# Second attention of a two-layer encoder: weight loads and low parts one at a time, late operand tiles in places of their own, and part of the third norm inside its last steps

## The chip, the cores and the metric

The kernel runs on one core of a Trainium2 chip. The metric is the device time of one execution in microseconds (us). All five engines work on one program and meet only at semaphores: TensorE (PE in the profile) multiplies, VectorE (DVE), ScalarE (ACT) and GpSimd (POOL) work elementwise, and SyncE (SP) issues most of the DMAs.

## The reference

Two layers over 1024 rows of 1024 values, all in float32. What matters here is the second layer's mixer and the norms around it:

```python
def odd_mixer(xn, w_in, w_out, sinks, rel_bias):
    q, k, v = jnp.split(xn @ w_in, [qw, qw + kw], axis=-1)     # 16 query heads, 2 key/value heads of 64
    out = swa_sink_attention(...)                              # keys: own chunk of 64 and the one before, a sink per head
    return out @ w_out

for i in range(DEPTH):
    xn = rms_norm(h, g[0]); mix = even_mixer(xn) if i % 2 == 0 else odd_mixer(xn)
    h = h + rms_norm(mix, g[1])
    f = sqrelu_mlp(rms_norm(h, g[2]))
    h = h + rms_norm(f, g[3])
```

In the kernel's count, "the third norm" is the pair around the second mixer's end: `rms_norm(mix, g[1])`, the sum with `h`, and `rms_norm(h, g[2])` of layer 1.

## The kernel before, in words

Every float32 product is done as three matmuls of split numbers (a high and a low part, high*high + high*low + low*high), so each weight tile needs a high part (ScalarE, `split_hi`) and a low part (`split_lo` on GpSimd, in the second attention `weight_low` on VectorE).

The second attention runs 32 steps g (`STEP1`): one step is four heads of one key/value head against one tile of 128 rows. In a step PE computes the next step's four logits (128x192), the values of the step before, the transposes of this step's exponentials (L2777) and of the inverse sums (L2787). VectorE takes the logits out of PSUM with the bias and the row minimum (L2313), takes the low parts of the transposed exponentials (L2321) and multiplies the values by the inverse sums (L2340). ScalarE does the high parts and the exponentials, GpSimd splits the output of each step, and SyncE writes it to `cat_scratch` ("spill").

Into the steps a "fill" is worked: a half row of the output projection (12 matmuls of 128x512: the first six ahead of the transposes, six behind). `FILL1` gives each step its fill k. Fills 32 to 47 multiply the first four tiles of the concatenated heads (T_O1 to T_O1+3 of the weights) for eight row tiles, fills 48 to 55 the last four (T_O1+4 to T_O1+7) for row tiles 0 to 3. Before, fills stand in steps 5 to 20 and 23 to 30. Each pair of fills needs a "unit tile" (`unit_tile`, 512 KB in two DMAs) that SyncE reads back from `cat_scratch` once the steps before it have been spilled; two buffers alternate. VectorE adds each fill into `acc` (`take_fill`).

Row tiles 4 to 7 of the last four weight tiles are done behind the attention, in `pe_out1`: tiles 4 and 5 from the two buffers of `unit_tile`, 6 and 7 from `late_units`. The third norm (`norm(3)` on ScalarE, `last_chunk_and_norm(3)` on VectorE) follows: squares of each row (L1366), square roots, product with the gains (L1923), sum with h (L1942), squares again, scaling (L1394), and then PE transposes the scaled rows (L578) and starts the MLP's first matmul. All engines execute their own instructions strictly in the written order, and so does the SyncE queue. The places that the change touches on SyncE and VectorE are, before:

```python
            if g == 1:                                         # SyncE, sp_attn1
                for n in range(T_O1 + 4, T_O1 + 8):
                    load_tile(sp, n, tile_src(n))
            if g in (22, 23):                                  # VectorE, dve_attn1, behind probs_low
                for n in range(T_O1 + 4 + 2 * (g - 22), T_O1 + 6 + 2 * (g - 22)):
                    weight_low(n)
```

In `pe_attn1` the fourth logits of a step wait until VectorE has taken the first (`l1_free`, n - 2), and the values wait for both low parts (`t1_free`).

## Time and profile before

| | |
|---|---|
| time, 3 runs | median 2552.21 us (2549.10 to 2555.14) |
| profiled execution | 2550.85 us, span 2548.8 us, mean granted clock 0.981 |
| busy | PE 2417.9 us (95%), DVE 1707.7 (67%), ACT 1183.6 (46%), POOL 1472.0 (58%) |
| chain that ended last | PE 80%, DVE 7%, ACT 5%, issue 3%, DMA 3%, POOL 2% |
| second attention | from about 1669 to 1863.5 us of the span |

Times in the rows are microseconds from the span's start unless they are marked ns. A row of a timeline is: start, duration, engine, line, operation, output <- inputs, shape, count, and in brackets how long the engine sat idle before it and who released it. "issue" as a releaser means that the profile shows nothing that the engine waited for. The transposes of the exponentials (L2777) serve as a clock of the steps: there is one group of them in each.

### The profile page before, as it was taken

What the parts mean: (1) busy time and instruction counts of PE and PEld (TensorE: products, weight loads), DVE (VectorE), ACT (ScalarE), POOL (GpSimd) and SP (SyncE); (2) the same over time, 40 slices, a digit from 0 to 9 for tenths busy, and PEclk for the clock granted to TensorE, in tenths of its full rate; (3) what the DMA queues carried; (4) which work ended last, traced back from release to release, by engine and by line L of the source; (5) the groups of instructions that cost most, each with busy time, mean ns of one, the idle gap of its engine ahead of it and who ended that gap; (6) DMA issues with size and microseconds to landing.
All of it is one profiled execution on the core that took longest, in us unless ns stands there. A gap on an engine that the chain in (4) does not pass through costs nothing.

```text
span 2548.8 us, 34095 instructions
## 1 busy us (share of the span) xinstructions
PE 2417.9 (95%) x11680; PEld 1989.2 (78%) x11680; DVE 1707.7 (67%) x2857; ACT 1183.6 (46%) x2025; POOL 1472.0 (58%) x815
## 2 busy tenths in 40 slices
PE   7899999898998999999999999979889999999997
PEld 5689888776776778888778887868777888778886
DVE  5469999667775486555666686157778656566676
ACT  5442533556664274444343335255566444434331
POOL 2111578645553149877778643346645878577961
PEclk9899999899999999999999999989999999999999
DMA  5390644733555624555645445655553554754343
GB/s 149 64 130 26 133 99 134 239 102 98 157 135 166 215 79 141 165 152 158 228 163 165 141 134 154 154 145 137 150 160 100 170 148 141 258 184 140 115 141 132
DMA packets 330517, 369.64 MB, mean 145 GB/s; under 512 B 14003, under 2 KB 229587, under 8 KB 328325
## 3 DMA queue, kind: packets, MB, share of 16 engines
q1 hardware_dynamic: 321748, 351.96, 47.3%
q10 hardware_dynamic: 8352, 15.21, 2.1%
q8 instruction: 83, 1.36, 0.2%
q0 software_dynamic: 272, 0.62, 0.1%
q14 instruction: 62, 0.50, 0.1%
HBM read 237.18 MB, written 130.55 MB: 144 GB/s over the span
## 4 chain that ended last, share of the span: by engine, by line
PE 80%; DVE 7%; ACT 5%; issue 3%; DMA 3%; POOL 2%; SPq 0%; DVEq 0%; ACTq 0%; POOLq 0%
PE ps L461 75%; PE ps L2703 2%; PE ps L2777 1%; DMA h_operand_raw<-h_operand_scratch 1%; ACT relu_scores L1532 1%; DVE masks L2093 1%; POOL w_split L416 1%; DVE acc L1923 1%; DVE probs_T L2262 1%; ACT junk L1366 1%; DVE logits L2227 1%; PE ps L2712 1%; PE ps L578 1%; DMA hidden<-cat_scratch 1%; PE ps L2787 0%
## 5 line engine op out<-in xcount | busy, mean ns | idle before, releaser
L461 PE MATMUL ps<-xn_T,w_split 128*128 128x512 f32 (+1 forms) x2928 | 676.4, 390 | 2.2 <-ACT x_sums L1409 2.0
L461 PEld LDWEIGHTS ps<-xn_T,w_split 128*128 128x128 f32 (+1 forms) x2928 | 546.3, 187 | 119.9 <-DVE xn_T L2026 2.5
L461 PE MATMUL ps<-w_operand,h_operand 128*128 128x512 f32 x2016 | 464.1, 392 | 12.9 <-DVE acc L2499 6.0
L416 POOL TENSOR_TENSOR w_split<-w_raw,w_split 128x1024 fp32r<-128x1024 f32 x76 | 193.7, 2560 | 454.2 <-ACT w_split L409 453.8
L461 PEld LDWEIGHTS ps<-w_operand,h_operand 128*128 128x128 f32 x2016 | 381.1, 189 | 95.9 <-issue 11.5
L1280 POOL TENSOR_TENSOR w_split<-w_raw,w_split 128x512 fp32r<-128x512 f32 x168 | 244.3, 1466 | 101.7 <-ACT w_split L1787 100.3
L461 PE MATMUL ps<-x_sums_high,w_split 128*128 128x512 f32 x896 | 284.9, 389 | 0.0
L1312 POOL TENSOR_TENSOR w_operand<-w_block,w_operand 128x2048 fp32r<-128x2048 f32 x42 | 207.7, 4946 | 112.5 <-ACT w_operand L1807 112.3
L2501 DVE TENSOR_TENSOR acc<-acc,ps 128x512 f32<-128x512 f32 x288 | 185.3, 681 | 120.0 <-PE ps L461 119.4
L461 PE MATMUL ps<-w_split,unit_tile 128*128 128x512 f32 x720 | 200.0, 412 | 19.9 <-issue 10.5
L1794 ACT ACTIVATE h_operand<-h_operand_raw 128x2048 fp32r<-128x2048 f32 (+1 forms) x56 | 95.3, 1702 | 261.7 <-DMA h_operand_raw<-h_operand_scratch 261.7
L2431 DVE TENSOR_TENSOR h_operand<-h_operand_raw,h_operand 128x2048 fp32r<-128x2048 f32 (+1 forms) x56 | 172.1, 3073 | 60.6 <-ACT h_operand L1794 60.4
L461 PEld LDWEIGHTS ps<-x_sums_high,w_split 128*128 128x128 f32 x896 | 168.2, 188 | 34.9
L461 PE MATMUL ps<-w_split,hidden 128*128 128x512 f32 x768 | 178.7, 394 | 7.2 <-DMA hidden<-cat_scratch 6.0
L1787 ACT ACTIVATE w_split<-w_raw 128x512 fp32r<-128x512 f32 x168 | 105.1, 629 | 163.9 <-PE ps L461 159.5
L461 PEld LDWEIGHTS ps<-w_split,hidden 128*128 128x128 f32 x768 | 145.6, 190 | 38.4 <-DMA hidden<-cat_scratch 6.4
L461 PE MATMUL ps<-x_sums_low,w_split 128*128 128x512 f32 x448 | 174.3, 389 | 0.0
L2113 DVE TENSOR_SCALAR_CACHE_REDUCE sel_flag<-masks,sel_bound 128x1024 uint8<-128x1024 f32 (+2 forms) x192 | 169.0, 943 | 1.1
L461 PEld LDWEIGHTS ps<-w_split,unit_tile 128*128 128x128 f32 x720 | 130.7, 194 | 46.3 <-issue 14.6
L1694 ACT ACTIVATE probs_T<-ps 128x512 fp32r<-128x512 f32 x144 | 83.2, 592 | 117.7 <-PE ps L2703 115.4
L1318 POOL TENSOR_TENSOR w_block<-w_block,w_block 128x2048 f32<-128x2048 f32 x24 | 131.3, 5471 | 0.0
L2262 DVE TENSOR_TENSOR probs_T<-ps,probs_T 128x512 fp32r<-128x512 f32 x144 | 98.0, 688 | 44.8 <-ACT probs_T L1694 43.9
(282 smaller groups left out, 4234.8 us busy)
## 6 DMA issues: line engine op xcount, KB each, us to landing
h_operand_raw<-h_operand_scratch SPq DMA_DIRECT2D x42, 1024.0 KB, 5.4
w_raw<-in_w SPq DMA_DIRECT2D x72, 512.0 KB, 8.0
w_block<-in_w SPq DMA_DIRECT2D x48, 512.0 KB, 6.0
q_scratch<-q_split SPq DMA_DIRECT2D x128, 128.0 KB, 2.6
cat_scratch<-attn_out_split SPq DMA_DIRECT2D x128, 128.0 KB, 2.6
w_raw<-in_w_in SPq DMA_DIRECT2D x30, 512.0 KB, 5.2
unit_tile<-cat_scratch SPq DMA_DIRECT2D x60, 256.0 KB, 3.7
q_tile<-q_scratch ACTq DMA_DIRECT2D x58, 256.0 KB, 2.7
```

Source lines behind the costliest of these rows:

```text
L416: nc.gpsimd.tensor_tensor(whl[:, n0 % 4, 1, :], wraw[:, n0 % 4, :], whl[:, n0 % 4, 0, :].bitcast(F32), ALU.subtract).then_inc(w_lo, 1)
L461: return nc.tensor.matmul(out_ap, stat, mov, start=start, stop=stop)
L1280: nc.gpsimd.tensor_tensor(w1_split(L, k, 1), w1_operand(L, k), w1_split(L, k, 0).bitcast(F32), ALU.subtract).then_inc(w1_lo, 1)
L1312: nc.gpsimd.tensor_tensor(w_split2(z, 1), w_operand2(z), w_split2(z, 0).bitcast(F32), ALU.subtract).then_inc(w2_lo, 1)
L1318: nc.gpsimd.tensor_tensor(dst, x, y, op).then_inc(w2_sum, 1)
L1694: nc.scalar.activation(pT[:, x % 4, 0, :], ps[:, 4 + y % 2, :], ACT.Copy).then_inc(c_hi, 1)
L1787: nc.scalar.activation(w1_split(L, k, 0), w1_operand(L, k), ACT.Copy).then_inc(w1_hi, 1)
L1794: nc.scalar.activation(h_split(z, 0), h_split(z, 1, raw=True), ACT.Copy).then_inc(h2_hi, 1)
L2113: return tick(nc.vector.tensor_scalar(flag[:, n % 2, 0:(picks[k] + 1) * P], row(picks[k]), bound[:, k:k + 1].bitcast(F32), None, op, ALU.a ...
L2262: nc.vector.tensor_tensor(pT[:, x % 4, 1, :], ps[:, 4 + y % 2, :], pT[:, x % 4, 0, :].bitcast(F32), ALU.subtract).then_inc(c_free, 1)
L2431: nc.vector.tensor_tensor(h_split(z, 1), h_split(z, 1, raw=True), h_split(z, 0).bitcast(F32), ALU.subtract).then_inc(h2_lo, 1)
L2501: last = nc.vector.tensor_tensor(e, e, o, ALU.add)
```

## The change

Seven edits, all in or next to the second attention:

1. `FILL1`: the fills 32 to 47 stand in steps 6 to 21 (5 to 20 before), the fills 48 to 55 in steps 24 to 31 (23 to 30 before).
2. SyncE loads the weight tiles T_O1+4 to T_O1+7 one at a time behind the spills of steps 8, 10, 12 and 14, not all four behind step 1; and the tiles T_F1 to T_F1+2 of the MLP behind steps 26, 28 and 30, T_F1+3 behind everything, not all four behind step 25.
3. VectorE does the four low parts of T_O1+4 to T_O1+7 one at a time between logits (`LOWS1`), not two and two behind the low parts of steps 22 and 23. ScalarE's four high parts stay behind steps 21 and 22.
4. The unit of row tile 4 has a buffer of its own (`unit_tile_4`), loaded behind step 27. The unit of row tile 5 goes to the first unit buffer, as soon as fill 53 has been taken (step 29), and needs the spills up to step 27.
5. The scaling of the first row tile in the third norm waits in addition for the matmuls of row tile 4 (`b_full`), because `unit_tile_4` lies in the place of `xn`.
6. ScalarE squares the rows of tiles 0, 1 and 2 behind its work of steps 26, 28 and 30, with the root of tiles 0 and 1 behind step 28.
7. VectorE does the inverse root of tiles 0 and 1 and the gain product of tile 0 behind step 29, the gain product of tile 1 and the sum of tile 0 behind step 30, the sum of tile 1 in step 31.

SyncE's queue at the start of the second attention, before: `cat_scratch` is a spill, `unit_tile` the load of a unit, `w_raw` a weight tile.

```order
L1088 DMA q_scratch<-q_split_167 64x4x128 x8
L819 DMA cat_scratch<-attn_out_split_176 64x4x128 x4
L431 DMA w_raw<-in_c_out 128x1024 x4
L748 DMA unit_tile_181<-cat_scratch 128x4x128 x2
L819 DMA cat_scratch<-attn_out_split_176 64x4x128 x4
L748 DMA unit_tile_181<-cat_scratch 128x4x128 x2
```

and now:

```order
L1099 DMA q_scratch<-q_split_167 64x4x128 x8
L825 DMA cat_scratch<-attn_out_split_176 64x4x128 x4
L751 DMA unit_tile_181<-cat_scratch 128x4x128 x2
L825 DMA cat_scratch<-attn_out_split_176 64x4x128 x4
L751 DMA unit_tile_181<-cat_scratch 128x4x128 x2
L825 DMA cat_scratch<-attn_out_split_176 64x4x128 x6
L751 DMA unit_tile_181<-cat_scratch 128x4x128 x2
L825 DMA cat_scratch<-attn_out_split_176 64x4x128 x4
L434 DMA w_raw<-in_c_out 128x1024
```

The four weight tiles no longer stand ahead of the first unit; the first of them follows three units later.

SyncE's queue at the end of the attention, before: `late_units` are the units of row tiles 6 and 7, `h_in` the rows of h for the norm.

```order
L819 DMA cat_scratch<-attn_out_split_176 64x4x128 x4
L748 DMA late_units<-cat_scratch 128x4x128 x2
L718 DMA h_in<-h_scratch 128x1024 x2
L748 DMA unit_tile_181<-cat_scratch 128x4x128 x2
L819 DMA cat_scratch<-attn_out_split_176 64x4x128 x4
L748 DMA late_units<-cat_scratch 128x4x128 x2
L718 DMA h_in<-h_scratch 128x1024
```

and now:

```order
L751 DMA unit_tile_183<-cat_scratch 128x4x128 x2
L825 DMA cat_scratch<-attn_out_split_176 64x4x128 x2
L434 DMA w_raw<-in_w 128x8x128
L751 DMA unit_tile_181<-cat_scratch 128x4x128 x2
L825 DMA cat_scratch<-attn_out_split_176 64x4x128 x2
L751 DMA late_units<-cat_scratch 128x4x128 x2
L721 DMA h_in<-h_scratch 128x1024 x2
L825 DMA cat_scratch<-attn_out_split_176 64x4x128 x2
L434 DMA w_raw<-in_w 128x8x128
L825 DMA cat_scratch<-attn_out_split_176 64x4x128 x2
L751 DMA late_units<-cat_scratch 128x4x128 x2
L434 DMA w_raw<-in_w 128x8x128
```

The units of row tiles 4 and 5 moved ahead of the spill of step 29 and of the two loads of h; a weight tile stands ahead of the last spill.

VectorE in steps 22 and 23, before (w_split is the low part of a weight tile, logits the four logits of the next step; reads of the row minimum and repeated rows are left out by the dots):

```order
L2321 TENSOR_TENSOR probs_T_odd<-ps,probs_T_odd 64x512
L2321 TENSOR_TENSOR probs_T_tile<-ps,probs_T_tile 128x512
L2313 ISA logits_172,row_min_all<-ps,bias_186,neg_sinks 128x192
...
L2358 RECIPROCAL prob_inv<-prob_sums 128x4
L2340 TENSOR_TENSOR attn_out_177<-ps,rec_den_179 128x512
L2321 TENSOR_TENSOR probs_T_odd<-ps,probs_T_odd 64x512
L2321 TENSOR_TENSOR probs_T_tile<-ps,probs_T_tile 128x512
L2345 TENSOR_TENSOR w_split<-w_raw,w_split 128x1024 x2
L2313 ISA logits_172,row_min_all<-ps,bias_186,neg_sinks 128x192
```

and now, from the end of step 22:

```order
L2368 TENSOR_TENSOR probs_T_tile<-ps,probs_T_tile 128x512
L2360 ISA logits_172,row_min_all<-ps,bias_187,neg_sinks 128x192
...
L2392 TENSOR_TENSOR w_split<-w_raw,w_split 128x1024
L2360 ISA logits_172,row_min_all<-ps,bias_187,neg_sinks 128x192
...
L2392 TENSOR_TENSOR w_split<-w_raw,w_split 128x1024
L2360 ISA logits_172,row_min_all<-ps,bias_187,neg_sinks 128x192
...
L2407 RECIPROCAL prob_inv<-prob_sums 128x4
L2387 TENSOR_TENSOR attn_out_177<-ps,rec_den_179 128x512
L2368 TENSOR_TENSOR probs_T_odd<-ps,probs_T_odd 64x512
```

The pair of low parts stood behind the low part of the probabilities and ahead of all logits of the next step; now each low part stands between two logits.

The diff, cut to its core:

```diff
...
 T_BASE1 = [sum(1 if b == 0 else 2 for _, b in STEP1[:g]) for g in range(HG * NB + 1)]
-FILL1 = {g: [32 + g - 5] if 5 <= g < 21 else [48 + g - 23] if 23 <= g < 31 else [] for g in range(HG * NB)}
+FILL1 = {g: [32 + g - 6] if 6 <= g < 22 else [48 + g - 24] if 24 <= g else [] for g in range(HG * NB)}
+LOWS1 = {(22, 2): T_O1 + 4, (23, 0): T_O1 + 5, (23, 2): T_O1 + 6, (24, 0): T_O1 + 7}
 X0 = [sum(KEYS0[b % NB] for b in range(g)) for g in range(HG * NB + 1)]
...
     late = at("late_units", [P, 2, 4, 2, P], F32R, D0)
+    unit_4 = at("unit_tile_4", [P, 4, 2, P], F32R, XT0 + 41 * K)
     part = at("part_sum", [P, 2, 512], F32, D0 + 76 * K)
...
     cat_first, cat_rest = S("cat_last_first"), S("cat_last_rest")
+    u4_ld = S("unit_tile_4_ld")
     w1_ld = [S("w1_ld_even"), S("w1_ld_odd")]
...
             u = k // 2 + 2
-            if k % 2 and u < 30:
+            if k % 2 and u < 28:
                 step_pair_spilled(2 * (u - 16))
                 fill_units(sp, 1, u)
+            if k == 53:
+                step_pair_spilled(27)
+                unit_tiles(sp, fu1[:, 0], 1, 5, fu_ld[0])
 
...
             if g == 1:
-                for n in range(T_O1 + 4, T_O1 + 8):
-                    load_tile(sp, n, tile_src(n))
                 for e in range(2):
                     sp.wait_ge(q_sp[e], 1024)
+            if g in (8, 10, 12, 14):
+                n = T_O1 + 4 + (g - 8) // 2
+                load_tile(sp, n, tile_src(n))
+            if g in (26, 28, 30):
+                n = T_F1 + (g - 26) // 2
+                load_tile(sp, n, tile_src(n))
+            if g == 27:
+                step_pair_spilled(25)
+                unit_tiles(sp, unit_4[:], 1, 4, u4_ld)
             if g in (1, 3):
...
                     load_h(sp, 3, t)
-            if g == 25:
-                for n in range(T_F1, T_F1 + 4):
-                    load_tile(sp, n, tile_src(n))
             if g == 29:
...
         unit_tiles(sp, late[:, 1], 1, 7, cat_rest)
+        load_tile(sp, T_F1 + 3, tile_src(T_F1 + 3))
 
...
                     act.wait_ge(o_sp[e], 16 + 1024)
+                act.wait_ge(b_full, B_O1 + 2)
             nc.scalar.activation(xn[:, 0, :, t * P:(t + 1) * P], acc[:, t, :].rearrange("p (k m) -> p k m", k=KT), ACT.Copy,
...
 
+        def first_tiles(g):
+            if g == 26:
+                square_a(0, 3)
+            if g == 28:
+                square_a(1, 3)
+                root_a(0, 2)
+            if g == 30:
+                square_a(2, 3)
         def norm(s, between=None):
-            square_a(0, s)
-            square_a(1, s)
-            root_a(0, 2)
-            square_a(2, s)
+            if s != 3:
+                square_a(0, s)
+                square_a(1, s)
+                root_a(0, 2)
+                square_a(2, s)
             square_a(3, s)
...
         split_hi(act, T_O1 + 3)
-        act_attn1(act)
+        act_attn1(act, first_tiles)
         norm(3)
...
 
-    def act_attn1(act):
+    def act_attn1(act, first_tiles):
 
...
                 load_q(act, qst1, g + 5, q_tile1(g + 5))
+            first_tiles(g)
 
...
 
+        def row_root(s, p):
+            dve.wait_ge(n_sa, 4 * (s - 1) + p + 1)
+            rstd_q(rsa, sda, ssa, slice(2 * p, 2 * p + 2), None)
+        def row_product(s, t):
+            nc.vector.scalar_tensor_tensor(acc[:, t, :], acc[:, t, :], rsa[:, t:t + 1], gb[:],
+                                           ALU.mult, ALU.mult).then_inc(n_y, 1)
+        def row_sum(s, t):
+            dve.wait_ge(h_ld[t], 16 * (s + 1))
+            dve.wait_ge(n_y, 8 * (s - 1) + t + 1)
+            nc.vector.tensor_tensor(acc[:, t, :], acc[:, t, :], hres[:, t % 4, :], ALU.add).then_inc(n_h, 1)
+        def first_tiles(g):
+            if g == 29:
+                dve.wait_ge(gb_ld, 16 * 3)
+                row_root(3, 0)
+                row_product(3, 0)
+            if g == 30:
+                row_product(3, 1)
+                row_sum(3, 0)
+            if g == 31:
+                row_sum(3, 1)
         def last_chunk_and_norm(s):
...
 
...
+            if s != 3:
+                adds(0)
+                adds(1)
+                stage_a(0)
+                y(0)
+                adds(2)
+                y(1)
+                h(0)
+                h(1)
+                adds(3)
             stage_a(1)
...
             last.then_inc(a_free, 1)
-        dve_attn1(dve)
+        dve_attn1(dve, first_tiles)
         dve.wait_ge(fo_free, 56)
...
 
-    def dve_attn1(dve):
+    def dve_attn1(dve, first_tiles):
 
...
             todo = list(range(4)) if g + 1 < HG * NB else []
-            for _ in range(LEAD1 if todo else 0):
-                logits(g + 1, todo.pop(0))
+            for j in todo:
+                logits(g + 1, j)
+                if (g, j) in LOWS1:
+                    weight_low(LOWS1[g, j])
             dve.wait_ge(e1_ok, 4 * g + 4)
...
                 q += 1
-            for j in todo:
-                logits(g + 1, j)
             probs_low(pL1[:, s, 1, :], ps[:, 4 + q % 2, :], pL1[:, s, 0, :], q)
-            if g in (22, 23):
-                for n in range(T_O1 + 4 + 2 * (g - 22), T_O1 + 6 + 2 * (g - 22)):
-                    weight_low(n)
             for k in FILL1[g]:
                 take_fill(k)
+            first_tiles(g)
         output(HG * NB - 1)
...
 
-            units = fu1[:, t % 2] if t < 6 else late[:, t % 2]
+            units = unit_4 if t == 4 else fu1[:, 0] if t == 5 else late[:, t % 2]
             n, o = T_O1 + 4 + j, ps[:, 4 + f % 4, :]
...
 
-            if t < 6:
-                pe.wait_ge(fu_ld[t % 2], 32 * 15)
+            if t == 4:
+                pe.wait_ge(u4_ld, 32)
+            elif t == 5:
+                pe.wait_ge(fu_ld[0], 32 * 15)
             else:
...
```

## Rows read from the trace of the kernel before

**Rows 1.** Waits of PE from 1669 to 1864: engine line, releaser: us, times, longest.

```profile
PE ps L461 <- issue: 10.5, 2, 8.9
```

**Rows 2.** PE's timeline at the first fill: start, us, line, op, tiles, idle before.

```profile
1687.88 1.04 PE L2777 MATMUL ps<-ident,exps 128*64 128x128 f32 x8
1700.59 2.90 PE L461 MATMUL ps<-w_split,unit_tile 128*128 128x512 f32 x6 [8.85 <-issue]
1709.96 1.03 PE L2777 MATMUL ps<-ident,exps 128*64 128x128 f32 x8
```

**Rows 3.** SyncE's timeline at the same place, DMA issues.

```profile
1688.27 2.04 SPq L431 DMA_DIRECT2D w_raw<-in_c_out  x4
1690.50 1.30 SPq L748 DMA_DIRECT2D unit_tile<-cat_scratch  x2
```

**Rows 4.** Landing of unit_tile transfers: issues from 1688 to 1700, then all of 1660 to 1880.

```profile
DMA to landing us min/median/max: 7.8/8.7/9.5
...
DMA to landing us min/median/max: 2.9/3.8/9.5
```

**Rows 5.** PE's timeline at the weight low parts.

```profile
1793.90 1.04 PE L2777 MATMUL ps<-ident,exps 128*64 128x128 f32 x8
1797.62 1.04 PE L2777 MATMUL ps<-ident,exps 128*64 128x128 f32 x8
1805.86 0.74 PE L461 MATMUL ps<-k_split,q_tile 128*128 128x192 f32 x2 [3.40 <-DVE row_min_all L2313]
1814.60 2.93 PE L461 MATMUL ps<-w_split,unit_tile 128*128 128x512 f32 x6 [3.09 <-DVE w_split L2345]
1820.59 1.03 PE L2777 MATMUL ps<-ident,exps 128*64 128x128 f32 x8
```

**Rows 6.** VectorE's timeline at the weight low parts.

```profile
1801.58 3.88 DVE L2345 TENSOR_TENSOR w_split<-w_raw,w_split 128x1024 fp32r<-128x1024 f32 x2
1812.19 2.35 DVE L2345 TENSOR_TENSOR w_split<-w_raw,w_split 128x1024 fp32r<-128x1024 f32 x2
```

**Rows 7.** PE's timeline at the end of the attention and after it.

```profile
1863.55 5.61 PE L461 MATMUL ps<-w_split,unit_tile 128*128 128x512 f32 x24
1874.96 7.82 PE L461 MATMUL ps<-w_split,unit_tile 128*128 128x512 f32 x24 [5.79 <-DMA unit_tile<-cat_scratch]
1888.06 1.91 PE L578 MATMUL ps<-ident,xn 128*128 128x128 f32 x16
```

**Rows 8.** Windows: us, busy by engine (instructions), PEclk, DMA share, GB/s.

```profile
1706.00:1792.00 86.00, 85.65 (x519) 72.33 (x519) 62.09 (x196) 48.79 (x166) 55.18 (x59) 1.00 0.56 135
1812.00:1822.00 10.00, 7.40 (x36) 6.37 (x37) 5.52 (x15) 2.56 (x9) 1.21 (x2) 0.83 0.21 52
```

**Rows 9.** GpSimd's timeline beside the low parts.

```profile
1802.25 2.13 POOL L1262 TENSOR_TENSOR attn_out_split<-attn_out,attn_out_low 64x512 fp32r<-64x512 f32 x1
```

**Rows 10.** Instructions on acc, 1500 to 1950: ns min/median/max.

```profile
L1366 ACT ACTIVATE junk<-acc x32: 1040/1060/1071, 1508.6 to 1915.4; 128x1024 f32<-128x1024 f32 x32
L1923 DVE SCALAR_TENSOR_TENSOR acc<-acc,rstd_a,gain_rows x16: 1273/1285/3419, 1512.2 to 1909.7; 128x1024 f32<-128x1024 f32 x16
L1942 DVE TENSOR_TENSOR acc<-acc,h_in x16: 1209/1216/1226, 1516.4 to 1914.1; 128x1024 f32<-128x1024 f32 x16
```

**Rows 11.** VectorE's timeline, first logits of step 30.

```profile
1854.40 0.41 DVE L2313 CUSTOM_DVE_ANT_0 logits<-ps,bias,neg_sinks 128x192 f32<-128x192 f32 x1
```

**Rows 12.** ScalarE's timeline in step 30 and the third norm.

```profile
1857.35 0.59 ACT L1740 ACTIVATE probs_T_odd<-ps 64x512 fp32r<-64x512 f32 x1 [2.50 <-PE ps L2777]
1864.69 1.28 ACT L1383 ACT_TABLE_LOAD   x1
1865.98 0.30 ACT L1383 ACTIVATE std_a<-sumsq_a,eps_quarter 128x2 f32<-128x2 f32 x1
1878.94 2.19 ACT L1394 ACTIVATE xn<-acc,rstd_b 128x1024 f32<-128x1024 f32 x2 [3.51 <-DVE rstd_b L1894]
```

**Rows 13.** SyncE's timeline at the last unit tile.

```profile
1876.33 0.92 SPq L748 DMA_DIRECT2D late_units<-cat_scratch  x2
```

23 lines of the change are left out of this document (5 added, 18 removed).

## The prediction, made before the changed kernel was run

> **What bounds the kernel now.** I read the page first: PE is busy 95% of the span and holds most of the chain that ended last, so time can come only from where PE idles or runs at its lower clock. The change lies between 1669 and 1930 us, so I read the waits of PE in that stretch, then PE's timeline around each of them, then what the releasing engine did. Four places come out.
>
> First fill, step 5. PE waits 8.85 us and the profile names no engine [rows 1, 2]. The fill needs the first unit tile. SyncE issued four weight tiles (2 MB) at 1688.27 and the unit behind them at 1690.50 [rows 3]; the unit took 7.8 and 9.5 us for its two halves, where the median over all units is 3.8 [rows 4]. 1690.50 plus its own issue and 9.5 is 1700.5, which is when PE goes on. So the unit is late because of what lay ahead of it in the queue.
>
> Weight low parts, steps 22 and 23. From 1797.62 to 1820.59 PE waits once 3.40 us for VectorE's row minimum and once 3.09 us for the low part of a weight tile [rows 5]. VectorE spends 3.88 us on one pair and 2.35 on the other [rows 6], ahead of the logits.
>
> Step 28 to 29: the second unnamed wait, 10.5 - 8.9 = 1.6 us [rows 1]. SyncE had four MLP tiles ahead of that unit.
>
> Behind the attention: PE does row tile 4, waits 5.79 us for the unit of tile 5, and does the 24 matmuls of that tile in 7.82 instead of 5.61 us [rows 7]. It reaches the transposes of the norm at 1888.06, 24.5 us after the attention ended (1863.55).
>
> After each wait the matmuls are slow: six take 2.90 and 2.93 us [rows 2, 5] while 24 in 5.61 makes 1.40 for six [rows 7]. The mean granted clock is 1.00 from 1706 to 1792, where no wait stands, and 0.83 from 1812 to 1822 [rows 8], a mix of the levels 1.2 and 2.4 GHz. So each wait costs its own length and some 1.5 us more.
>
> **The change part by part.** The clean pace: from the transposes of step 6 (1709.96) to those of step 21 (1793.90) lie 15 steps less one half fill of 1.40 us, so a step with a fill is (83.94 + 1.40) / 15 = 5.69 us; one without is 1797.62 - 1793.90 = 3.72 [rows 2, 5]. 24 fills in 32 steps stay 24 fills, so moving them costs nothing clean, except in the last step; there the fill covers PE's waits for VectorE, and I count 0.3 us more than before.
>
> What goes:
> - First fill: the transposes of step 4 to those of step 6 take 1709.96 - 1687.88 = 22.1 us; clean they are 3.72 + 1.40 + 5.69 = 10.8. Excess 11.3. Now the weight tiles are three units further back. The unit can be issued at about 1690.5 (it waits for the spill of step 1, which is not moved) and lands at the median at 1694.9; PE needs it one step later than before, at 1691.74 (the wait's start, 1700.59 - 8.85) + 3.72 = 1695.5. So the whole 11.3 goes, with a margin under 1 us. What is late next is nothing: the second unit has two more steps.
> - Low parts: 1820.59 - 1797.62 = 23.0 us against 10.8 clean, excess 12.2.
> - Step 28 to 29: 1.6.
> Together 25.1 us.
>
> What comes instead, inside the steps:
> - The low parts still have to be done by VectorE, and in the steps without a fill it has no slack to speak of (3.72 us of work and waits). One low part costs 1.18 us (half of 2.35) when GpSimd is still, and 1.94 (half of 3.88) beside GpSimd, whose own instruction stretched to 2.13 us [rows 6, 9]. I take 1.5. In step 22 it partly hides behind ScalarE's high parts: 1.4 counted. In step 23 two: 3.0. In step 24 the step has a fill, and VectorE's slack takes the fourth: 0. Bounds for the sum of 4.4: 1.2 if ScalarE hides all but one; 7.8 if all four show at 1.94.
> - PE now idles some 2 to 3 us in each of these two steps, so I expect part of the slow clock to remain: 1.3 us (bounds 0 and 3).
> - VectorE's norm work behind step 29: four small operations (0.8 us) and a product of 1.29 us at the median [rows 10], 2.1 us. Before, VectorE takes the first logits of step 30 at 1854.40 directly behind its fill, with no idle time [rows 11], and PE's fourth logits wait for the first; so nearly all shows: 2.0. The product and sum of step 30 (1.29 + 1.21, [rows 10]) stand where no logits follow; PE waits only for the reciprocal and the low parts: 0.6. The product's longest was 3.42 us [rows 10]; if both products meet GpSimd it is 1.5 more.
> - ScalarE's squares and root: it idles 2.50 us per step before the transposes arrive [rows 12]. In step 28 it gets a square (1.06 and its sum's read, 1.2 [rows 10]), a table load of 1.28 and a root (0.3) [rows 12], 2.7 in all, so 0.2 late, and a second load of 1.28 in step 29 ahead of the exponentials. VectorE is later than that in step 29 anyway: 0 here, 1.5 at most.
> Together 4.4 + 1.3 + 2.6 + 0.3 = 8.6 us.
>
> The attention thus ends 25.1 - 8.6 = 16.5 us earlier.
>
> Behind the attention PE needs 3 x 5.61 = 16.8 us for row tiles 4 to 6; both units are issued before the last spills, so the wait of 5.79 and the slow matmuls (2.2) go. But then the norm is not ready, and it becomes the bound. Its chain, counted from the attention's end: the spill of step 31 must have landed before the first scaling writes; before, SyncE issued the last unit, which waits for just that spill, at 1876.33 [rows 13], 12.8 us after the end, and the GpSimd work ahead of it is unchanged (now also a 512 KB tile ahead of that spill). VectorE's own side (root, two products, fill sums, root, about 10 us) is ready sooner. So scaling starts at 12.5; two scalings 2.19 [rows 12], two squares 2.3, root and VectorE's inverse 1.2, two scalings 2.19: 20.4. Transposes at 20.5 instead of 24.5: 4.0 gained. Bounds: 7.7 (PE alone, 16.8) and 0 (the spill lands 4 us later). PE's idle 3.7 us before them leaves slow matmuls again, mostly in the shadow of VectorE, which is busy throughout the next 30 us: -0.5.
>
> Sum: 16.5 + 4.0 - 0.5 = 20.0 us. The profiled execution (2550.85, span 2548.8) lies 1.4 us under the median 2552.2; the difference is applied to the median: 2552.2 - 20.0 = **2532 us**.
>
> On the table load the trace shows 1.28 us and the root starting 0.01 us behind it, at 1865.98 [rows 12]. The Trainium skill ("ScalarE: Activation LUTs", section What ACT_TABLE_LOAD costs) gives about 1.28 us for the load and about 1.38 us of drain beside it for every switch. That speaks against the change, which adds two switches; by that rule the gain would be 1 to 2.5 us smaller. The trace of before shows no such drain behind its one load here.
>
> On the low parts the two durations 1.18 and 1.94 [rows 6] and GpSimd's 2.13 [rows 9] show that the two engines hold each other up. The Trainium skill ("SBUF — State Buffer", section Who interferes with whom, and the reading of its diagram) calls this an exclusive lock against a VectorE operation with two SBUF inputs. By that rule a low part, product or sum could wait for a whole GpSimd instruction; with every one of them hit the gain would be some 4 us smaller.
>
> **The rivals.**
> - The first unit is still late. For it: the margin is 0.6 us and the unit once took 9.5. Against: what stood ahead is gone. At 9.5 us PE would wait 5 us and run slowly for 1.5: 2532 + 6.5 = 2538.5.
> - The tail gives nothing, because the last spill, behind a 512 KB tile and two loads of h, lands at 16 or later: 2532 + 4 = 2536.
> - VectorE meets GpSimd everywhere: low parts at 1.94 all showing (+3.4) and products at 2 us and more (+1.5): 2537.
> - A table switch is dearer than its row: if each holds ScalarE for twice its 1.28 us [rows 12], step 28 gets 4.0 us of new work against 2.5 idle, and step 29 is late by another 1.3; with VectorE's lateness over part of it, +2: 2534. Against it: the root stands right behind the load in the trace. The Trainium skill's drain, above, would be such a mechanism.
> - The norm's tail is freer than I count (the spill lands at 9 to 10 us because GpSimd is done earlier): -3.5, 2528.5.
> - Slower than before: PE stays at the lower clock from step 22 to the attention's end. The place is the two steps in which it idles; the price is one step's pace, since PE has no idle time in a step with a fill: at half clock 5.69 becomes about 11.4. From the fourth such step on the 20 us are used up, with all eight it is 2532 + 45 = 2577. Against it: after 3.09 us idle the six slow matmuls at 1814.60 were followed by normal ones before 1820.59 [rows 5].
>
> **How the numbers follow.** Forecast 0.50, late first unit 0.10, empty tail 0.13, VectorE beside GpSimd 0.10, table 0.05, freer tail 0.09, slow clock 0.03. The forecast's own range is 2529 to 2535. With the others the range is 2525 to 2541, which leaves out the slow clock and coincidences of two rivals. A measurement tells 0.2%, 5.1 us, from no change: no other case but the slow clock lies above 2547. Slower 0.03, within 0.02, faster 0.95.
>
> **What would show it.** Right: in the changed profile PE has no wait over 1 us at its first fill, and the first unit lands in under 5 us. Two waits of 1 to 4 us stand in steps 22 and 23, none for `w_split`. The step 29 to 30 is about 7.7 us, with PE released by the row minimum. No wait for `unit_tile` behind the attention, but one of 3 to 4 us before the transposes of xn, which ScalarE's scaling releases; the distance from the attention's end to these transposes is 20 to 21 us. Two more table loads, 1.28 us each. Wrong: a wait at the first fill over 2 us, a distance of 24 at the end, or steps 24 to 31 slower than 5.7 apart from steps 29 to 31.

## The result

| | before | after |
|---|---|---|
| median (lowest to highest) | 2552.11 us (2549.1 to 2555.14) | 2533.46 us (2530.19 to 2535.32) |
| span of the profiled execution | 2548.8 us | 2530.6 us |

The ratio is 0.9926, with a 95% interval of 0.9908 to 0.9943: 18.65 us faster, where 20.0 was forecast and 2532 stood for the time.

To see where it came from, I cut the span at marks that every profile has: the transposes of step 4 (A), the end of the attention (B, the first matmul of row tile 4), the transposes of the scaled rows (X), PE's first long run on them (C), the second group's transposes (D) and its first 128x512 matmuls (E). All columns are us of the profiled executions; "scaling" is ScalarE's first L1406 (L1394 before), counted from B; the last column is the median.

| kernel | A to B | scaling | B to X | B to C | C to D | D to E | A to E | median |
|---|---|---|---|---|---|---|---|---|
| before | 175.67 | 15.39 | 24.51 | 34.01 | 21.87 | 6.94 | 238.49 | 2552.11 |
| after | 159.76 | 12.16 | 19.96 | 30.91 | 24.12 | 7.15 | 221.94 | 2533.46 |
| e1_loads_back | 165.91 | 12.13 | 19.94 | 30.77 | 21.85 | 6.73 | 225.26 | 2536.05 |
| e2_loads_alone | 170.66 | 15.37 | 24.70 | 33.94 | 21.85 | 6.75 | 233.20 | 2546.95 |
| e3_lows_paired | 165.60 | 12.15 | 19.96 | 32.09 | 21.88 | 6.72 | 226.29 | 2536.89 |
| e4_norm_out | 156.33 | 14.61 | 22.42 | 33.25 | 21.88 | 6.71 | 218.17 | 2529.73 |
| e5_spill_slot | 159.79 | 9.46 | 17.27 | 28.11 | 21.88 | 6.69 | 216.47 | 2528.57 |
| e6_unit5_late | 159.79 | 12.91 | 25.28 | 34.53 | 24.11 | 7.16 | 225.59 | 2535.92 |
| e7_pool_waits | 161.30 | 12.13 | 19.94 | 30.88 | 21.92 | 7.59 | 221.69 | 2536.55 |
| e8_slot_and_pool | 159.82 | 9.46 | 17.27 | 28.09 | 23.53 | 7.00 | 218.44 | 2529.07 |
| e9_slot_norm_out | 156.53 | 14.62 | 22.43 | 33.26 | 21.85 | 6.72 | 218.36 | 2529.90 |
| e10_norm_later | 157.95 | 11.09 | 18.91 | 29.83 | 21.89 | 6.72 | 216.39 | 2526.20 |
| e11_short_lows | 158.89 | 12.16 | 19.98 | 31.84 | 21.85 | 6.33 | 218.91 | 2528.38 |
| e12_lows_spread | 157.51 | 11.07 | 18.88 | 29.80 | 21.87 | 6.74 | 215.92 | 2524.78 |

Most stretches repeat to 0.1 us from profile to profile where nothing in them was edited; the exceptions are named below, for they are part of the answer. One of them touches A to B everywhere: the distance from the transposes of step 23 to those of step 24 is 9.32 to 9.37 us in most profiles with this code and 9.57 to 9.81 in four (norm out, slot with norm out, norm work later, short low parts), and I don't know why; a difference under 0.5 us in A to B is therefore no finding. A ratio has an interval of 0.001 to 0.0026 to either side, 3 to 7 us, and what lies outside A to E varies between 2305.3 and 2314.7 us. So the experiments are judged by the stretches, and the medians only say that nothing was lost elsewhere. From before to after A to E gives 16.55 us of the span's 18.2; the other 1.65 lies outside, where no line of the diff reaches, and I don't explain it.

### The profile page after: what moved, and what is told of

It reads as the page before. It is cut to its first block, busy times and chain, and to the rows that moved or that the text cites. A ratio compares the mean times of both kernels' runs of the same rounds, so it can differ in the third digit from the quotient of the medians.

```text
span 2530.6 us, 34098 instructions
## 1 busy us (share of the span) xinstructions
PE 2414.0 (95%) x11680; PEld 1989.6 (79%) x11680; DVE 1710.8 (68%) x2857; ACT 1186.1 (47%) x2027; POOL 1466.1 (58%) x815
## 4 chain that ended last, share of the span: by engine, by line
PE 75%; POOL 6%; DVE 6%; issue 5%; ACT 5%; DMA 3%; SPq 0%; POOLq 0%; DVEq 0%; ACTq 0%
PE ps L464 72%; PE ps L2748 2%; POOL attn_out_split L1273 2%; POOL attn_out L1271 2%; PE ps L581 1%; DMA h_operand_raw<-h_operand_scratch 1%; ACT relu_scores L1554 1%; ACT junk L1377 1%; POOL w_split L419 1%; POOL attn_out_split L1269 1%; DVE masks L2140 1%; POOL attn_out_low L1266 1%; DVE logits L2274 1%; DVE probs_T L2309 1%; DVE acc L1942 1%
## 5 line engine op out<-in xcount | busy, mean ns | idle before, releaser
L464 PE MATMUL ps<-w_split,unit_tile 128*128 128x512 f32 x720 | 194.3, 403 | 0.8 <-DVE acc L2379 0.3
L464 PE MATMUL ps<-k_split,q_tile 128*128 128x192 f32 (+4 forms) x592 | 120.5, 328 | 5.1 <-DVE row_min_all L2289 2.5
```

The source lines that it names most:

```text
L464: return nc.tensor.matmul(out_ap, stat, mov, start=start, stop=stop)
```

## The profile after

First fill, PE's timeline and SyncE's, which answer to [rows 2, 3], and the landing of the units at this place and from 1660 to 1880 [rows 4]:

```profile
1688.73 1.03 PE L2822 MATMUL ps<-ident,exps 128*64 128x128 f32 x8
1692.43 1.04 PE L2822 MATMUL ps<-ident,exps 128*64 128x128 f32 x8
1696.15 1.58 PE L464 MATMUL ps<-w_split,unit_tile 128*128 128x512 f32 x6
```

```profile
1691.36 1.30 SPq L751 DMA_DIRECT2D unit_tile<-cat_scratch  x2
```

```profile
DMA to landing us min/median/max: 3.0/3.6/4.3
...
DMA to landing us min/median/max: 2.8/3.9/5.9
```

The wait of 8.85 us is gone, the six matmuls take 1.58 in place of 2.90, and a unit lands here in 4.3 at most in place of 9.5 (5.9 at most over the whole stretch).

Low parts: PE's timeline, VectorE's and GpSimd's, and the granted clock (window, busy time of PE, PEld, DVE, ACT, POOL, then PEclk, DMA share, GB/s), against [rows 5, 6, 8, 9]:

```profile
1789.68 0.62 PE L2832 MATMUL ps<-ident,prob_inv 128*128 128x128 f32 x4 [1.41 <-DVE prob_inv L2407]
1796.69 0.79 PE L2832 MATMUL ps<-ident,prob_inv 128*128 128x128 f32 x4 [3.29 <-DVE prob_inv L2407]
1797.13 1.57 PE L464 MATMUL ps<-k_split,q_tile 128*128 128x192 f32 x6
```

```profile
1787.89 1.23 DVE L2392 TENSOR_TENSOR w_split<-w_raw,w_split 128x1024 fp32r<-128x1024 f32 x1 [0.33 <-ACT w_split L412]
1791.80 2.11 DVE L2392 TENSOR_TENSOR w_split<-w_raw,w_split 128x1024 fp32r<-128x1024 f32 x1
1794.51 1.61 DVE L2392 TENSOR_TENSOR w_split<-w_raw,w_split 128x1024 fp32r<-128x1024 f32 x1
1798.81 2.08 DVE L2392 TENSOR_TENSOR w_split<-w_raw,w_split 128x1024 fp32r<-128x1024 f32 x1
```

```profile
1706.00:1789.00 83.00, 81.92 (x500) 69.11 (x498) 60.40 (x190) 48.28 (x160) 56.25 (x59) 1.00 0.68 179
1796.00:1800.00 4.00, 3.31 (x14) 3.06 (x15) 3.94 (x10) 1.31 (x5) 2.59 (x4) 0.63 0.59 131
```

Two waits stand here, as forecast, but what ends them is not the row minimum but the reciprocal of the exponentials' sums (`prob_inv`), which VectorE takes behind the low parts: they hold up the end of the same step, not the next step's logits. Behind the longer wait PE is granted 0.63 of its clock.

The last steps and what follows [rows 7, 11, 12, 13]; PE, ScalarE and SyncE:

```profile
1836.46 0.47 PE L464 MATMUL ps<-k_split,q_tile 128*128 128x192 f32 x2 [2.01 <-DVE row_min_all L2360]
1838.34 1.91 PE L2822 MATMUL ps<-ident,exps 128*64 128x128 f32 x8
...
1848.49 11.06 PE L464 MATMUL ps<-w_split,unit_tile 128*128 128x512 f32 x48
1859.39 5.60 PE L464 MATMUL ps<-w_split,late_units 128*128 128x512 f32 x24
1868.45 3.49 PE L581 MATMUL ps<-ident,xn 128*128 128x128 f32 x16 [3.47 <-ACT xn L1406]
1871.60 3.23 PE L464 MATMUL ps<-w_split,late_units 128*128 128x512 f32 x12
```

```profile
1829.53 1.28 ACT L1394 ACT_TABLE_LOAD   x1
1830.82 0.29 ACT L1394 ACTIVATE std_a<-sumsq_a,eps_quarter 128x2 f32<-128x2 f32 x1
1832.10 1.28 ACT L1750 ACT_TABLE_LOAD   x1
1833.39 0.46 ACT L1750 ACTIVATE exps<-logits,row_min_all 128x193 f32<-128x193 f32 x1
1860.65 2.19 ACT L1406 ACTIVATE xn<-acc,rstd_b 128x1024 f32<-128x1024 f32 x2 [6.62 <-DMA cat_scratch<-attn_out_split]
1866.21 2.19 ACT L1406 ACTIVATE xn<-acc,rstd_b 128x1024 f32<-128x1024 f32 x2 [0.82 <-DVE rstd_b L1917]
```

```profile
1857.30 1.24 SPq L825 DMA_DIRECT2D cat_scratch<-attn_out_split  x2
1860.56 0.93 SPq L751 DMA_DIRECT2D late_units<-cat_scratch  x2
```

In step 29 PE waits 2.01 us for the row minimum behind VectorE's norm work, as forecast, and the next transposes take 1.91 in place of 1.03. Row tiles 4 and 5 go through in 48 matmuls without a wait. Then the norm binds: ScalarE sits idle for 6.62 us until the last spill, issued at 1857.30, has landed, and starts to scale 12.16 us behind the attention's end (forecast: 12.5). VectorE's own side was ready before that, with the last operation of its root:

```profile
1857.77 0.17 DVE L1917 RECIPROCAL rstd_b<-newton 128x2 f32<-128x2 f32 x1
```

Behind its wait of 3.47 us PE is slow: 16 transposes take 3.49 us where they took 1.91 before [rows 7]. Then it runs without a wait up to C, at 1879.40.

More is lost between C and D. PE waits there for GpSimd's low part of a weight and for VectorE's share of the scaling:

```profile
1896.35 5.73 PE L464 MATMUL ps<-xn_T,w_split 128*128 128x512 f32 x24 [0.39 <-POOL w_split L419]
1903.52 1.53 PE L581 MATMUL ps<-ident,xn 128*128 128x128 f32 x12 [1.43 <-DVE xn L1925]
```

VectorE and GpSimd ahead of these waits:

```profile
1878.67 1.27 DVE L1935 SCALAR_TENSOR_TENSOR acc<-acc,rstd_a,gain_rows 128x1024 f32<-128x1024 f32 x1
1879.86 6.81 DVE L1942 TENSOR_TENSOR acc<-acc,h_in 128x1024 f32<-128x1024 f32 x2
```

```profile
1878.75 3.45 POOL L419 TENSOR_TENSOR w_split<-w_raw,w_split 128x1024 fp32r<-128x1024 f32 x1 [0.80 <-ACT w_split L412]
1883.19 2.40 POOL L419 TENSOR_TENSOR w_split<-w_raw,w_split 128x1024 fp32r<-128x1024 f32 x1 [0.99 <-ACT w_split L412]
```

Two sums that take 1.2 each elsewhere [rows 10] take 6.81 together, each beside one low part of GpSimd. In the profile of before this pair took:

```profile
1900.02 2.35 DVE L1942 TENSOR_TENSOR acc<-acc,h_in 128x1024 f32<-128x1024 f32 x2
```

## The experiments

**Loads back.** The changed kernel with the four weight tiles behind step 1 again.

```diff
+            if g == 1:
+                for n in range(T_O1 + 4, T_O1 + 8):
+                    load_tile(sp, n, tile_src(n))
-            if g in (8, 10, 12, 14):
-                n = T_O1 + 4 + (g - 8) // 2
-                load_tile(sp, n, tile_src(n))
```

> The changed kernel with the four weight tiles T_O1+4 to T_O1+7 loaded all behind step 1 again, all else as changed. Theory (queue): the first unit is late because of the 2 MB ahead of it. It should take 8 to 10 us to land again, PE should wait 4 to 5 us at its first fill (not 8.85, since the fill now stands a step of 3.7 us later) and run slowly for some 1.5 us: 5 to 7 us slower than the changed kernel. Rival (the fill's place): moving the first fill one step back is what took the wait away; then PE waits less than 1 us and the time is that of the changed kernel.

Ratio 0.9945 (0.9929 to 0.9962). PE's first fill, and the landing of the units issued here:

```profile
1701.10 2.90 PE L464 MATMUL ps<-w_split,unit_tile 128*128 128x512 f32 x6 [5.36 <-issue]
```

```profile
DMA to landing us min/median/max: 8.6/9.1/9.6
```

The wait and the slow matmuls are back, and A to B is 6.2 us longer. (At the first fill itself it is 7.3; behind the wait of step 29 the matmuls of this profile keep the full clock, those of the changed kernel's don't, which gives 1.2 back.) That what lies ahead in the queue makes the unit late is shown. The first fill in step 6 in place of 5 is the other part of the cure: before, the same delay made a wait of 8.85.

**Loads alone.** The kernel before with only these loads moved to steps 8 to 14 (the same lines with + and - exchanged).

> The kernel before, with only the loads of T_O1+4 to T_O1+7 moved behind the spills of steps 8, 10, 12 and 14. Theory (queue): the unit lands in 3 to 4.5 us; PE, which is ready at its fill in step 5, still waits 2 to 3 us, since it is there a step earlier than in the changed kernel. Of the 11.3 us excess at the first fill 7 to 8 go: 7 to 8 us faster than the kernel before. Rival (the fill's place): nothing goes, the wait stays 8 to 9 us.

Ratio 0.9989 (0.9979 to 1.0000), 10 runs. A to B is 5.0 us shorter, below what I expected: the fill still stands in step 5, so PE waits 3.17 us for a unit that takes 3.1 to 3.9 to land, and its next matmuls are slow. The excess at the first fill falls from 11.3 us to 6.1. So the two edits don't share the 11.3 us in a fixed way: the loads take 5.2 of it where the fill stays early and 7.3 where it is late (loads back), the later fill 6.1 or 3.9.

**Low parts paired.** The changed kernel with its low parts two and two, as before.

```diff
-                if (g, j) in LOWS1:
-                    weight_low(LOWS1[g, j])
+            if g in (22, 23):
+                for n in range(T_O1 + 4 + 2 * (g - 22), T_O1 + 6 + 2 * (g - 22)):
+                    weight_low(n)
```

> The changed kernel with the low parts of T_O1+4 to T_O1+7 two and two behind the low parts of the probabilities in steps 22 and 23 again; the fills stay in steps 24 to 31. Theory (place between logits): a pair stands ahead of all logits of the next step, PE's fourth logits wait for it twice by 2.4 to 3.9 us and run slowly behind it; the excess of steps 22 to 24 grows from 5.7 us to 9 to 11: 3.5 to 5 us slower than the changed kernel. Rival (the extra step without a fill does it): the excess stays at 6 to 7, 0 to 1 us slower.

Ratio 0.9952 (0.9935 to 0.9969). A to B is 5.8 us longer, of which 5.9 in steps 22 to 24 (8.38, 11.02 and 6.65 between transposes, against 5.13, 9.37 and 5.69). PE:

```profile
1794.99 0.74 PE L464 MATMUL ps<-k_split,q_tile 128*128 128x192 f32 x2 [3.57 <-DVE row_min_all L2360]
1803.41 0.74 PE L464 MATMUL ps<-k_split,q_tile 128*128 128x192 f32 x2 [3.71 <-DVE row_min_all L2360]
```

Placing them singly is worth 5.8 us, a little more than the 3.5 to 5 expected. Both pairs fall beside GpSimd here (4.05 and 4.30 us, where before one took 3.88 and the other 2.35); that this makes the difference isn't tested.

**Norm out.** The changed kernel with edits 6 and 7 undone: squares, roots, products and sums of the first tiles behind the attention again.

```diff
-            first_tiles(g)
...
-            if s != 3:
-                adds(0)
+            adds(0)
```

> The changed kernel with the norm's first half for tiles 0 to 2 back behind the attention, on ScalarE and VectorE. Theory (the last spill bounds the tail): the attention ends about 3.5 us earlier (the wait of 2.0 us in step 29, the slow matmuls behind it, the products in step 30 go), and the distance from its end to the transposes of xn grows from 20.0 to about 23 us, because VectorE and not the spill releases the scaling. Net within 1 us of the changed kernel. Rival (the moved part shortens the chain by all its work, some 8 us): 4 us or more slower than the changed kernel.

Ratio 0.9916 (0.9890 to 0.9942). The attention is 3.4 us shorter and B to C 2.3 longer; up to C the moved part of the norm loses 1.1 us (1.5 without the 0.44 us by which step 23 differs). VectorE's later root now starts the scaling, at 14.61. (C to D is another 2.2 shorter, which is the collision below and no merit of this edit.)

**Spill slot.** The output of a step lies in one of two slots of one buffer. The last step's slot is where the first scaled rows are written. Here the slots are exchanged, and ScalarE waits for the last spill only before its fifth scaling.

```diff
-                             ohl1[:, g % 2, l, :]
+                             ohl1[:, 1 - g % 2, l, :]
...
-                for e in range(2):
-                    act.wait_ge(o_sp[e], 16 + 1024)
+                act.wait_ge(o_sp[0], 16 + 1024)
```

> The changed kernel with the two slots of the last high and low parts of the attention's output exchanged, so that the spill of step 31 no longer reads the memory into which the first scaled rows are written; ScalarE waits for that spill only before the fifth scaling. Theory (the last spill sets when the scaling starts, 12.2 us behind the attention's end, while VectorE was ready at 9.5): the scaling starts at about 9.6, the transposes come 17.0 to 17.5 us behind the attention's end in place of 19.96, the wait ahead of them falls from 3.47 to about 1 us, and the time is 2 to 3 us shorter (about 2531). Rival (VectorE's root or its GpSimd neighbours set it): the distance stays within 1 us of 19.96 and the time does not change.

Ratio 0.9914 (0.9891 to 0.9938). ScalarE:

```profile
1855.67 2.20 ACT L1405 ACTIVATE xn<-acc,rstd_b 128x1024 f32<-128x1024 f32 x2 [3.93 <-DVE rstd_b L1918]
```

The scaling starts 9.46 us behind the attention's end, and VectorE ends the wait. B to X is 2.7 us shorter and B to C 2.8. That the last spill bound the changed kernel up to the scaling is shown. C to D is 2.2 us shorter as well, though nothing was edited there: the two sums take 1.21 each.

What binds at C is no longer the same. PE's first long run waits for VectorE, through the x sums:

```profile
1874.32 22.05 PE L464 MATMUL ps<-xn_T,w_split 128*128 128x512 f32 x96 [1.32 <-ACT x_sums L1420]
```

**Unit 5 late.** The changed kernel with row tile 5's unit loaded after fill 55 again.

```diff
-            if k == 53:
+            if k == 55:
                 step_pair_spilled(27)
-                unit_tiles(sp, fu1[:, 0], 1, 5, fu_ld[0])
+                unit_tiles(sp, fu1[:, 1], 1, 5, fu_ld[1])
```

> The changed kernel with the unit of row tile 5 loaded two fills later again, into the buffer that the last fill but one frees (as before the change), everything else as changed. Theory: the unit lands some 8 us after the attention's end, PE waits about 3 to 6 us for it between row tiles 4 and 5 and does the tile slowly (7.8 in place of 5.6); since the norm is bound by the last spill at 12.2 us, only what goes beyond the 3.5 us that PE waits anyhow shows: transposes at 22 to 25 in place of 19.96, 2 to 5 us slower (2536 to 2539). Rival (the wait for the unit lay wholly in the shadow of the norm): transposes stay at 20, no change (2533.5).

Ratio 0.9940 (0.9918 to 0.9963). PE:

```profile
1859.73 7.87 PE L464 MATMUL ps<-w_split,unit_tile 128*128 128x512 f32 x24 [6.50 <-DMA unit_tile<-cat_scratch]
1872.88 1.91 PE L581 MATMUL ps<-ident,xn 128*128 128x128 f32 x16
```

The wait of 5.79 of before is back as 6.50, with the slow tile behind it; of these 8.8 us, 5.3 show at X and 3.6 at C.

**GpSimd waits.** The changed kernel, in which GpSimd does its second low part of the third norm only after VectorE's sixth sum.

```diff
         for j in range(LOOK):
+            if s == 3 and j == 1:
+                pool.wait_ge(n_h, 8 * (s - 1) + 6)
             split_lo(pool, FIRST[s] + j)
```

> The changed kernel with GpSimd held, in the third norm, from its second MLP weight low part until VectorE has done six of the eight residual sums. Theory (the 3.4 us lost behind the norm are two sums of VectorE, 3.43 and 3.46 in place of 1.21, beside GpSimd's low parts): the sums of row tiles 4 and 5 fall back to 1.2 each, and from the first transposes of xn to the second group's long matmuls it takes 38.5 to 39.5 in place of 42.2; about 3 us faster (2530.5). Rival (the collision only moves on to the next products or x sums, or PE then waits for the weight's low parts): 41 to 43 us, no change.

Ratio 0.9943 (0.9921 to 0.9965). VectorE:

```profile
1881.21 2.35 DVE L1944 TENSOR_TENSOR acc<-acc,h_in 128x1024 f32<-128x1024 f32 x2
...
1887.25 2.19 DVE L1917 SCALAR_TENSOR_TENSOR newton<-sumsq_a,newton 128x2 f32<-128x2 f32 x1
...
1889.87 3.46 DVE L1980 TENSOR_TENSOR x_sums<-xn_T 128x1024 f32<-128x1024 f32 x1
```

The sums are back at 1.2, and C to D falls by 2.2 us to 21.92. From X to E it takes 40.45, above the 38.5 to 39.5 expected. The collision has moved, as the rival said: onto an operation of two columns, which takes 2.19 in place of 0.16, and an x sum. A to E is 0.25 us shorter than in the changed kernel, and the median shows no gain (its first fill also waited 1.34 us for its unit here, 1.5 us of A to B).

**Slot and wait together.** The edits of "spill slot" and "GpSimd waits" in one kernel.

> Both edits: slots of the last spill exchanged, and GpSimd held until six residual sums are done. If both theories hold, the two add: transposes at 17.0 to 17.5 behind the attention's end, 38.5 to 39.5 from there to the long matmuls, 5 to 6 us faster than the changed kernel (about 2528). If VectorE's work between the two is one chain that only starts earlier, the first gain is eaten in the second stretch (it then takes 41 to 42 again) and the sum is only 3 us (2530.5).

Ratio 0.9914 (0.9891 to 0.9937). X to E takes 41.36, as the second case said, but not by its mechanism: with the slot alone the two sums took 1.21 already, so the wait had nothing to cure. A to E is 218.44, 2.0 us more than with the slot alone, since C to D holds a wait of PE of 1.35 us for a weight's low part, which GpSimd now does later. Holding GpSimd back is no cure.

**Slot, norm out.** The edits of "spill slot" and "norm out" in one kernel.

> The slots of the last spill exchanged, and the norm's first half put back behind the attention. Theory (the moved norm work costs 3.4 us of steps 28 to 31; it pays only where VectorE, not the spill, starts the scaling): the attention takes 156.3 us from the transposes of step 4 to its end, the scaling starts on VectorE's root 14.5 us behind that end, the transposes of xn come at 22.4, and from the transposes of step 4 to these it takes 178.7 us, against 177.1 with the norm's first half inside and the slots exchanged: 1.5 us slower than that kernel, some 2530. Rival (the moved work is worth nothing in either case): the sum of the two stretches is 177 or less.

Ratio 0.9919 (0.9899 to 0.9939). A to X is 178.96 against 177.06 with the norm's part inside. So the moved norm work gains 1.9 us where the spill doesn't bind, and loses 1.1 (to C) where it does. Of the 1.9, 0.7 lie at the first fill and in step 23, where the two kernels are the same; 1.2 is what the edit is worth.

**Norm work one step later.** Slots exchanged; root and both products behind step 30, both sums behind step 31.

```diff
-            if g == 29:
+            if g == 30:
                 dve.wait_ge(gb_ld, 16 * 3)
                 row_root(3, 0)
                 row_product(3, 0)
-            if g == 30:
                 row_product(3, 1)
+            if g == 31:
                 row_sum(3, 0)
-            if g == 31:
                 row_sum(3, 1)
```

> The slots of the last spill exchanged, and VectorE's norm work moved one step back: root and both products behind step 30, both sums behind step 31, nothing behind step 29. Theory (the work behind step 29 shows since PE's logits of step 31 wait for VectorE; that behind step 30 hides half): step 29 falls from 8.1 to 5.7, step 30 grows by 0.8 to 1.5, the scaling starts 10 to 11 us behind the attention's end in place of 9.5, transposes at 17.5 to 18.5: together 0 to 1.5 us faster than the exchange alone, some 2528. Rival (step 30 is as tight as step 29): steps 29 and 30 together take 14.9 as before, no gain.

Ratio 0.9907 (0.9889 to 0.9925). Against the kernel with the slots exchanged, step 29 falls to 5.70 as expected, but the cost shows in step 31, as a wait of PE of 1.53 us, and in the sums, 3.80 for two. A to B is 1.84 shorter, B to C 1.72 longer: no gain that can be told.

**Short low parts.** The changed kernel, with GpSimd's low parts in the third norm over 32 of 1024 columns; the other columns are left out of the computation.

```diff
-                nc.gpsimd.tensor_tensor(whl[:, n0 % 4, 1, :], ...
+                nc.gpsimd.tensor_tensor(whl[:, n0 % 4, 1, :32], ...
```

> The changed kernel with GpSimd's four low parts of weights in the third norm cut to 32 of their 1024 columns, so that GpSimd hardly works there; the rest of these low parts is left out of the computation. Theory (the stretch from the first transposes of xn to the second group's long matmuls is VectorE's chain, stretched by GpSimd's low parts): every product, sum and x sum of VectorE takes its 1.2 to 1.3 us, and the stretch falls from 42.2 to 36 to 38 us; the time is 4 to 6 us shorter (2528 to 2530). Before the change the same stretch, 38.3, must then also hold 1.5 to 2 us of such waiting. Rival (the stretch is longer because PE comes to it with less work left or runs at its lower clock): it stays above 40.5.

Ratio 0.9914 (0.9896 to 0.9933). VectorE and GpSimd:

```profile
1878.51 1.28 DVE L1941 SCALAR_TENSOR_TENSOR acc<-acc,rstd_a,gain_rows 128x1024 f32<-128x1024 f32 x1
1879.70 2.36 DVE L1948 TENSOR_TENSOR acc<-acc,h_in 128x1024 f32<-128x1024 f32 x2
```

```profile
1874.52 0.26 POOL L1281 TENSOR_TENSOR w_split<-w_raw,w_split 128x32 fp32r<-128x32 f32 x1 [18.38 <-ACT w_split L412]
1878.60 3.58 POOL L1281 TENSOR_TENSOR w_split<-w_raw,w_split 128x32 fp32r<-128x32 f32 x1 [3.82 <-ACT w_split L412]
```

The sums are at 1.2 and C to D at 21.85. By itself this doesn't show that the short operations did it: in low parts paired GpSimd's operation has its full length, and the sums are at 1.2 too. What shows the cause of the 2.25 us is the row of profiles: in the two where a low part of GpSimd goes ahead of each sum (the changed kernel and unit 5 late) C to D takes 24.1, in the other twelve the sums are at 1.2 and it takes 21.85 to 21.92, but for 23.53 with its own wait of PE. And X to E is 40.04, not 36 to 38: 21.85 is PE's own time for the 96 matmuls of this stretch, and no shorter VectorE chain gets below it. Before, too, it was at this floor (21.87), and PE's one wait between X and D was 0.38 us, so my inference that before must hold 1.5 to 2 us of waiting there was wrong.

**Low parts spread.** The kernel "norm work one step later" with one low part in step 23 and two in step 24.

```diff
-LOWS1 = {(22, 2): T_O1 + 4, (23, 0): T_O1 + 5, (23, 2): T_O1 + 6, (24, 0): T_O1 + 7}
+LOWS1 = {(22, 2): T_O1 + 4, (23, 1): T_O1 + 5, (24, 0): T_O1 + 6, (24, 1): T_O1 + 7}
```

> The kernel with exchanged slots and the norm work one step back, and in it the third low part moved from step 23 to the head of step 24 and the fourth behind it (two low parts in a step that has a fill, one in step 23). Theory (a low part costs PE what it exceeds VectorE's slack by; in the changed kernel the reciprocal of step 24 is done at 1802.0 and PE takes it at 1802.61, so the slack left there is 0.6 us): the distance of the transposes of steps 23 and 24 falls from 9.4 to 9.6 to about 7, the next one grows from 5.7 to 6.5 to 7.5, together 1 to 2 us less, and the attention is that much shorter (156 to 157 in place of 157.95); about 2525. Rival (GpSimd's neighbour stretches whichever low parts there are, or PE falls to its lower clock in step 24 too, where it has twice the matmuls to do): the two distances sum to 15.1 to 15.3 as before, or more, no gain.

Ratio 0.9904 (0.9888 to 0.9921). The distances behind steps 23 and 24 are 8.05 and 6.57, 0.7 less than 9.62 and 5.70; the expected 1 to 2 did not come, since the three low parts in these two steps took 1.77, 2.09 and 1.96, all beside GpSimd's work. It has the lowest median of all, 2524.78, and A to E is 6.0 us shorter than in the changed kernel; by the intervals of the ratios alone the two can't be told apart.

## Why the prediction held, and where it was off

- First fill, -11.3: right. The excess of steps 4 and 5 is zero now, and both loads and later fill are needed for it. The margin is as thin as counted: the unit lands 4.3 us at most behind 1691.36 and PE uses it at 1696.15. In one later profile with the same loads it landed at 6.0 and PE waited 1.34, in another PE waited 0.23.
- Step 28 to 29, -1.6: right. It took 7.52 us before and takes 5.70 now, without a wait.
- Low parts, -12.2 + 4.4 + 1.3: right in sum. Excess now is 5.13 - 3.72 = 1.41 behind step 22 and 9.37 - 5.12 = 4.25 behind step 23, 5.66 against 5.7. The path was another: `prob_inv`, not the row minimum. And of the 6.5 us gained, undoing the single placement gives back 5.8; the rest isn't taken apart.
- The norm's part in the attention was mis-sized: 3.43 us (against norm out) where the sum had 2.6 (3.87 over the last three steps, where the odd 0.44 us of step 23 play no part). The wait is the predicted 2.01, but slow matmuls follow it, which the sum left out here. In the short low parts the same wait of 2.02 is followed by matmuls at the full clock, and there A to B is 158.89, so the norm's part costs 2.56. PE's transposes behind the wait in that kernel:

```profile
1838.29 1.03 PE L2828 MATMUL ps<-ident,exps 128*64 128x128 f32 x8
```

  The granted clock from 1837 to 1843 us is 0.72 in the changed kernel and 1.00 in this one. So the missing term is the lower clock behind a 2 us wait, 0.9 us in A to B (1.2 over the last three steps alone), and it comes in some profiles of the same code and not in others.
- Together the attention gained 15.9, forecast 16.5.
- Behind the attention: the distance to the transposes is 19.96, forecast 20.5, bound by the last spill, all as put. The step that failed is the next term of the sum, the "-0.5" for the slow matmuls behind PE's idle time, "mostly in the shadow of VectorE". The stretch behind the transposes, 38.31 before, is 42.22: 3.9 us lost. 1.45 us of it is lost up to C, and there VectorE cast no shadow. In the changed kernel PE works from X to C without a wait, and up to the second group of 16 transposes it needs 6.22 us in place of 4.49, at a granted clock of 0.84 (1868 to 1879) in place of 1.00 before. That costs 1.7 us, less 0.3 of a wait at C that is gone. Before, it was otherwise:

```profile
1892.72 3.32 DVE L1923 SCALAR_TENSOR_TENSOR acc<-acc,rstd_a,gain_rows 128x1024 f32<-128x1024 f32 x1
...
1897.56 22.03 PE L461 MATMUL ps<-xn_T,w_split 128*128 128x512 f32 x96 [0.38 <-ACT x_sums L1409]
```

  There VectorE did set C: between the two halves of the scaled rows' low parts it does a gain product, which took 3.32 us beside GpSimd in place of 1.28, and PE waited 0.38 us for the x sums behind it. In the changed kernel the same product takes 1.28, and PE is the later one. From X to C it takes 9.25 us where neither happens (unit 5 late, loads alone), 10.8 where only the product is held (norm out, spill slot, loads back, both with the slots exchanged), 10.9 at the lower clock in the changed kernel, and 11.9 and 12.1 at a clock of 0.76 and 0.74 (short low parts, low parts paired). So where the transposes follow ScalarE's scaling at once, either costs some 1.6 us; no profile has both. (Before, the held product cost 0.38 only, since PE came to its transposes 1.4 us behind the scaling.)
- The second part, 2.25 us, is VectorE's two sums beside GpSimd. I had priced such meetings for the moved products, not for the sums that stay behind, which the change shifts in time against GpSimd. Loads back and low parts paired have the same code from B on, and there C to D is 21.85 and 21.88, with the two sums at 2.35. In loads back GpSimd is elsewhere at that moment. In low parts paired it isn't: its low part starts 0.08 us behind VectorE's product, as in the changed kernel, and yet the two sums go first and GpSimd is held:

```profile
1885.69 9.08 POOL L419 TENSOR_TENSOR w_split<-w_raw,w_split 128x1024 fp32r<-128x1024 f32 x2 [1.71 <-ACT w_split L412]
```

  So the changed kernel loses this or not with nothing edited. Which engine goes first, at starts that agree to 0.01 us, stays open. The remaining 0.2 us of the 3.9 lie between D and E.
- Table loads: 1.28 us each, the next operation 0.01 us behind, so the rival with dearer switches falls. The slow clock that was to stay to the attention's end did not: steps 24 to 28 take 5.69 to 5.70.

That the time came out so near the forecast is in part luck. The two misses in these stretches (0.6 us in the attention, and 2.9 behind it, where 3.5 were forecast and 0.64 came) stood against 1.65 us outside of them that no term of the sum has.

## What to carry to other kernels

A gain at the end of a stage is worth what reaches the start of the next stage's first long run. Follow every engine up to there, and not only to the first instruction behind the wait: here PE's own work behind its idle time, at the lower clock, took back 1.45 us of 4.55 gained. Before work is moved ahead of a stage, see what else holds that stage: the norm's half cost 3.4 us inside the attention and gave back 2.3 while the last spill bound; with the spill's slot exchanged it gave back 5.2. And a transfer that is late for its queue's sake is cured both by what stands ahead of it and by when it is wanted.
